# Attention results moved from tile to tile on the chip, and a new order of combination and weight splitting

## What was changed

The 256 own rows no longer pass through DRAM. Sixteen far moves, two near moves and eight mid moves carry them from `att_part` straight to `late.parts`, a tile that lives on into the mixed stage; it lies over memory that the halo steps read, so all these moves stand behind the halo stores. SyncE moves the far rows of tile 1, GpSimd those of tile 2. Only the 2 halo rows still go through DRAM. In the mixed stage ScalarE and VectorE begin with the combination of tile 1, and the four splits of the main weights stand between later steps; the extra activation that loaded the Sqrt table ahead is gone.

```diff
         SPREADS = HEADS + 4
         SPREAD_FROM = 1
         SPLIT_FROM = NEAR_STEPS + WEIGH + 2
+
+        def far_moves(queue, t, done):
+
+            rows = FAR_Q // 2
+            for h in range(HEADS):
+                first = h * FAR_Q + t * rows
+                queue.dma_start(late.parts[:, t, 2 * HEADS + h], part[first:first + rows, FAR_AT:, h % 2]).then_inc(done, DMA)
 
         @block.sync
         def _(sp):
...
             sp.wait_ge(ahead.state_stored, 2 * DMA)
             sp.dma_start(v_far[:, :, :], v.rearrange("(p r) d -> p r d", r=FAR)).then_inc(far_vals_loaded, DMA)
 
-            own = partial[:, HALO:QUERIES]
-            for two in range(BLOCKS // 2):
-                sp.wait_ge(summed_copied, PAIRS * (two + 1))
-                sp.dma_start(own[0, two * P:(two + 1) * P].rearrange("t h d -> t (h d)"),
-                             part[:, NEAR_AT + two * PAIRS:NEAR_AT + (two + 1) * PAIRS].rearrange("p s e d -> p (s e d)")).then_inc(stored, DMA)
+            sp.wait_ge(summed_copied, NEAR_STEPS)
             late.load_weights(sp, late.KC - late.SIDE, late.KC)
-            for two in range(MID // 2):
-                sp.wait_ge(summed_copied, NEAR_STEPS + PAIRS * (two + 1))
-                for b in range(2):
-                    sp.dma_start(own[1].rearrange("(q r) h d -> r q (h d)", r=MID)[2 * two + b],
-                                 part[b * QB:(b + 1) * QB, MID_AT + two * PAIRS:MID_AT + (two + 1) * PAIRS].rearrange("p s e d -> p (s e d)")).then_inc(stored, DMA)
+            sp.wait_ge(summed_copied, 2 * NEAR_STEPS)
             late.load_rows(sp)
             late.load_weights(sp, 0, late.KC - late.SIDE)
+            sp.wait_ge(summed_copied, FAR_STEP)
             sp.wait_ge(stats_ready, 1)
-            sp.wait_ge(summed_copied, FAR_STEP)
             for q in range(HALO):
                 for e in range(2):
                     sp.dma_start(partial[0, q, e::2], part[2 * q + e::TILE, HALO_AT, e]).then_inc(stored, DMA)
                     for b in range(1, NB):
                         sp.dma_start(partial[b, q, e::2], part[e::TILE, HALO_AT + 1 + (b - 1) * HALO + q, e]).then_inc(stored, DMA)
+            for two in range(BLOCKS // 2):
+                sp.dma_start(late.parts[:, two, 0:HEADS].rearrange("p h d -> p (h d)"),
+                             part[:, NEAR_AT + two * PAIRS:NEAR_AT + (two + 1) * PAIRS].rearrange("p s e d -> p (s e d)")).then_inc(stored, DMA)
+            for r in range(MID):
+                two, b = divmod(r, 2)
+                for t in range(2):
+                    from_rows = slice(b * QB + t * QB // 2, b * QB + (t + 1) * QB // 2)
+                    sp.dma_start(late.parts[r::MID, t, HEADS:2 * HEADS].rearrange("p h d -> p (h d)"),
+                                 part[from_rows, MID_AT + two * PAIRS:MID_AT + (two + 1) * PAIRS].rearrange("p s e d -> p (s e d)")).then_inc(stored, DMA)
             sp.wait_ge(stats_ready, 2)
             sp.wait_ge(summed_copied, N)
-            for h in range(HEADS):
-                sp.dma_start(own[2].rearrange("(q r) h d -> h q r d", r=FAR)[h], part[h * FAR_Q:(h + 1) * FAR_Q, FAR_AT:, h % 2]).then_inc(stored, DMA)
-            stores = BLOCKS // 2 + MID + 2 * HALO * NB + HEADS
-            sp.wait_ge(stored, stores * DMA)
+            far_moves(sp, 0, stored)
+            sp.wait_ge(stored, (BLOCKS // 2 + 2 * MID + 2 * HALO * NB + HEADS) * DMA)
+            sp.wait_ge(stored_by_pool, HEADS * DMA)
 
         @block.gpsimd
         def _(pool):
             for tile in (q_halo, q_far):
                 nc.gpsimd.memset(tile[:, :, :, :], 0.0).then_inc(cleared, 1)
+            pool.wait_ge(stats_ready, 2)
+            pool.wait_ge(summed_copied, N)
+            far_moves(nc.gpsimd, 1, stored_by_pool)
 
         @block.tensor
         def _(pe):
...
         self.turned_at = self.turned_end - 2 * turned_bytes
         self.turned_hi, self.turned_lo = (keep.over(n, [P, self.tiles, SIDE, P], F32R, self.turned_at + i * turned_bytes)
                                           for i, n in enumerate(("side_turned_hi", "side_turned_lo")))
+        HEADS = self.AW // HEAD
+        self.parts_at = self.turned_at - (self.tiles - 1) * len(BRANCHES) * HEADS * ROW * 4
+        self.parts = keep.over("parts", [P, self.tiles - 1, len(BRANCHES) * HEADS, ROW], F32, self.parts_at)
         self.order = [*range(self.KC - SIDE, self.KC), *range(self.KC - SIDE)]
         self.gain, self.gain_cols, self.gain_loaded = keep.sb("gain", [P, self.KC]), gain_cols, keep.sem("gain_loaded")
         self.end = LATE_AT + (self.KC + self.tiles) * self.D * 4
...
-        part = st.sb("part", [P, TILES, NB * HEADS, ROW])
+        part = [st.sb("halo_part", [P, NB * HEADS, ROW])[:, :, :], *(late.parts[:, t] for t in range(TILES - 1))]
-        spare = part.rearrange("p t b d -> p t (b d)")
+        spare = [a.rearrange("p b d -> p (b d)") for a in part]
...
 
         @block.sync
         def _(sp):
-            for t in ORDER:
-                if t:
-                    row = HALO + (t - 1) * P
-                    src, dst = partial[:, row:row + P], part[:, t]
-                else:
-                    sp.wait_ge(part_cleared, 1)
-                    src, dst = partial[:, 0:HALO], part[P - HALO:P, t]
-                sp.dma_start(dst.rearrange("p (b h) d -> p b (h d)", b=NB), src.rearrange("b p h d -> p b (h d)")).then_inc(part_loaded[t], DMA)
+            sp.wait_ge(part_cleared, 1)
+            sp.dma_start(part[0][P - HALO:P].rearrange("p (b h) d -> p b (h d)", b=NB), partial.rearrange("b p h d -> p b (h d)")).then_inc(part_loaded, DMA)
             sp.dma_start(resid[:, :, :], late.x.rearrange("(n p) d -> p n d", p=P)).then_inc(input_loaded, DMA)
             for f in range(up.RING):
                 tile, src, loaded = up.load(f)
...
                 for src, blocks, cols in x_parts(t):
                     nc.scalar.copy(ahead.x_hi[:, blocks, cols], src).then_inc(x_hi_ready, 1)
 
+            def weigh_branches(t):
+                act.wait_ge(drop_ready, PLACE[t] + 1)
+                nc.scalar.activation(weight[:, t], drop[:, t], ACT.Exp, scale=-1.0).then_inc(weight_ready, 1)
+
+            weigh_branches(1)
+            weigh_branches(2)
             act.wait_ge(late.gain_loaded, DMA)
-            for k in range(MAIN):
-                split_weights(k)
-            for i, t in enumerate(ORDER):
-                act.wait_ge(drop_ready, i + 1)
-                nc.scalar.activation(weight[:, t], drop[:, t], ACT.Exp, scale=-1.0).then_inc(weight_ready, 1)
-            act.wait_ge(weight_ready, 1)
-            nc.scalar.activation(warm[:, :], weight[:, ORDER[0], 0, 0:1], ACT.Sqrt)
+            split_weights(0)
+            split_weights(1)
+            weigh_branches(0)
+            split_weights(2)
             normalise(1)
             split_rows(1)
+            split_weights(3)
             normalise(2)
             split_rows(2)
             normalise(0)
...
                                                ALU.mult, ALU.subtract).then_inc(w_lo_ready, 1)
 
             def by_branch(t):
-                return part[:, t].rearrange("p (b h) d -> p b h d", b=NB)
+                return part[t].rearrange("p (b h) d -> p b h d", b=NB)
 
             def drops(t):
                 least = by_branch(t)[:, :, :, 0]
-                dve.wait_ge(part_loaded[t], DMA)
                 if t == 0:
+                    dve.wait_ge(part_loaded, DMA)
                     dve.wait_ge(part_cleared, 1)
                 link(nc.vector.tensor_tensor(top[:, t], least[:, 0], least[:, 1], ALU.min))
                 link(nc.vector.tensor_tensor(top[:, t], top[:, t], least[:, 2], ALU.min))
...
                     nc.vector.tensor_tensor(ahead.x_lo[:, blocks, cols], src, ahead.x_hi[:, blocks, cols].bitcast(F32), ALU.subtract)
 
             dve.wait_ge(late.gain_loaded, DMA)
-            for k in range(MAIN):
-                split_weights(k)
-            for t in ORDER:
+            for t in ORDER[:-1]:
                 drops(t)
             combine(1)
+            drops(0)
             invert(1)
+            split_weights(0)
+            split_weights(1)
             combine(2)
             split_rows(1)
             invert(2)
+            split_weights(2)
+            split_weights(3)
             combine(0)
             split_rows(2)
             invert(0)
...
-    partial = scratch("branch_results", [NB, QUERIES, HEADS, ROW])
+    partial = scratch("branch_results", [NB, HALO, HEADS, ROW])
```

More of the change, by code:

```diff
@@ L1494, in attention @@
         q_far = st.sb("q_far", [P, PAIRS, FAR, 2 * FAR_Q])
+        halo_values_at = nc.sbuf_base
         v_halo_near, v_halo_mid = st.sb("v_halo_near", [HALF_KEYS, 2, VALS]), st.sb("v_halo_mid", [HALF_KEYS, 2, HALO, VALS])
+        assert halo_values_at <= late.parts_at, (halo_values_at, late.parts_at)
         assert nc.sbuf_base <= late.turned_at and late.turned_end <= late.w_hi_at <= ahead.masked_at, (nc.sbuf_base, late.turned_at)
@@ L1564, in attention @@
```

(18 more changed lines are left out.)

## The computation

```python
def dilated_branch(q, k, v, rel_bias, window, dil):
    """Causal dilated window attention: query t sees t, t-dil, ..., t-window."""
    ...
    s = jnp.einsum('brcqhd,brckhd->brchqk', qb, kw).astype(jnp.float32) * (Dh ** -0.5)
    s = s + jnp.transpose(bias, (2, 0, 1))
    s = jnp.where(valid, s, NEG_INF)
    m = jnp.max(s, axis=-1, keepdims=True)
    e = jnp.exp(s - m)
    den = jnp.sum(e, axis=-1)
    o = jnp.einsum('brchqk,brckhd->brcqhd', e, vw.astype(jnp.float32))
    ...

def dilated_attention(q, k, v, rel_bias):
    # branches (window, dilation): (128, 1) near, (512, 4) mid, (2048, 16) far
    ...
    wts = jax.nn.softmax(jnp.stack(lses), axis=0)
    o = jnp.sum(wts[..., None] * jnp.stack(outs), axis=0)
    return o.reshape(B, S, H * Dh)

def reference(...):
    ...
    z = rms_norm(h, norm_attn_g[i]) @ w_in[i]
    y_attn = dilated_attention(q, k, v, rel_bias).astype(h.dtype)
    y_sgu = spatial_gating(...)
    y_ssm = s5_ssm(...)
    mix = jnp.concatenate([rms_scale(y_attn), rms_scale(y_sgu), rms_scale(y_ssm)], axis=-1) * branch_norm_g[i]
    h = h + mix @ w_out[i]
    h = h + conv_ffn(rms_norm(h, norm_ffn_g[i]), ...)
    ...
```

## Baseline

| what | value |
|---|---|
| time of the kernel, median of 3 runs | 660.72 us (660.35 to 731.6) |
| the profiled execution's own time | 663.97 us |
| its span on the slowest core (core 5) | 662.3 us; the cores take 650.8 to 662.3 us |
| busy over the span | PE 92%, DVE 69%, ACT 48%, POOL 5% |
| mean granted TensorE clock of core 5 | 0.967 |
| near issues on SyncE (L1601) | 2, 0.33 us each, the last at 343.0 us |
| mid issues on SyncE (L1607) | 4, 0.45 to 0.58 us each, the last at 358.1 us |
| halo issues on SyncE (L1615, L1617) | 12, 0.49 to 0.55 us each, from 363.8 to 370.3 us |
| combination of tile 1 on DVE (L2035 to L2043) | 391.86 to 395.97 us |
| DMA issues on GpSimd at 270 to 311 us (L1396 to L1439) | 0.54 to 0.80 us each |
| loads of `mixed_part` | two of 792 KB and one of 12.4 KB, 7.0 us to landing |
| first FFN matmul | at 429.35 us |

### Profiler output for the unedited kernel

One profiled execution on the slowest core, in us unless ns is written; L12 is line 12 of the kernel. 1 busy time (PEld: TensorE's weight loads), 2 busy tenths in 40 slices (PEclk: granted clock), 3 DMA queues, 4 the chain that ended last, 5 costly groups with the idle time before them and its releaser, 6 DMA issues. The chain is left out here.

```text
span 662.3 us, 11027 instructions; the slowest of 8 cores (650.8 to 662.3 us)
## 1 busy us (share of the span) xinstructions
PE 607.6 (92%) x4268; PEld 517.4 (78%) x4268; DVE 455.6 (69%) x997; ACT 318.4 (48%) x558; POOL 33.1 (5%) x58
## 2 busy tenths in 40 slices
PE   3999999998999999899599699699999999999893
PEld 3887788887888677678366477499999999999782
DVE  4889894888974678347378466779777777776313
ACT  5865322434345332122387755367565555663422
POOL 1000030000000000731100000000000000000000
PEclk9999899999999999989799889989999999999998
DMA  7863253431447233693585678093565566540001
GB/s 197 258 194 93 51 170 121 155 103 48 160 131 200 73 77 94 157 220 91 133 316 183 168 249 268 0 317 124 216 221 220 223 223 223 191 191 33 0 1 64
DMA packets 45560, 101.94 MB, mean 154 GB/s; under 512 B 12597, under 2 KB 18757, under 8 KB 42356
## 3 DMA queue, kind: packets, MB, share of 16 engines
q1 hardware_dynamic: 43300, 95.86, 45.2%
q0 software_dynamic: 2208, 5.38, 3.9%
HBM read 92.85 MB, written 10.17 MB: 156 GB/s over the span
## 5 line engine op out<-in xcount | busy, mean ns | idle before, releaser
L93 PE MATMUL ffn_bank<-tail_x_hi,tail_up_hi 128*128 128x258 f32 x352 | 100.4, 285 | 1.4 <-PEq L64 1.4
L95 PE MATMUL ffn_bank<-tail_x_hi,tail_up_lo 128*128 128x258 f32 x352 | 100.1, 284 | 0.0
L94 PE MATMUL ffn_bank<-tail_x_lo,tail_up_hi 128*128 128x258 f32 x352 | 99.9, 284 | 0.0
L990 ACT CAST proj_x_hi<-proj_x_raw 128x512 fp32r<-128x512 f32 (+1 forms) x72 | 43.4, 606 | 103.2 <-DMA proj_x_raw<-in_x_by_residue 102.8
L1133 DVE TENSOR_TENSOR proj_x_lo<-proj_x_raw,proj_x_hi 128x512 fp32r<-128x512 f32 (+1 forms) x72 | 48.3, 674 | 53.7 <-ACT proj_x_hi L990 40.0
L2165 DVE TENSOR_TENSOR tail_up_lo<-tail_up_lo_raw,tail_up_hi 128x2048 fp32r<-128x2048 f32 x22 | 50.4, 2290 | 32.4 <-ACT tail_up_hi L2161 32.4
L93 PE MATMUL proj_bank<-proj_x_hi,proj_w_hi 128*128 128x512 f32 (+1 forms) x160 | 62.7, 392 | 10.2 <-DVE proj_x_lo L1133 10.2
L93 PEld LDWEIGHTS ffn_bank<-tail_x_hi,tail_up_hi 128*128 128x128 f32 x352 | 67.6, 192 | 2.5 <-issue 1.8
L94 PEld LDWEIGHTS ffn_bank<-tail_x_lo,tail_up_hi 128*128 128x128 f32 x352 | 67.8, 193 | 0.7
L95 PEld LDWEIGHTS ffn_bank<-tail_x_hi,tail_up_lo 128*128 128x128 f32 x352 | 67.3, 191 | 0.0
L94 PE MATMUL proj_bank<-proj_x_lo,proj_w_hi 128*128 128x512 f32 (+1 forms) x160 | 60.2, 376 | 0.0
(11 more groups left out here) (373 smaller groups left out, 1376.9 us busy)
## 6 DMA issues: line engine op xcount, KB each, us to landing
tail_up_lo_raw<-in_ffn_w_up SPq DMA_DIRECT2D x22, 1024.0 KB, 7.6
proj_x_raw<-in_x_by_residue SPq DMA_DIRECT2D x64, 256.0 KB, 2.9
ffn_down_lo_raw<-in_ffn_w_down SPq DMA_DIRECT2D x22, 512.0 KB, 4.7
proj_w_raw<-in_w_in SPq DMA_DIRECT2D x24, 256.0 KB, 4.1
value_rows<-proj_v_rows SPq DMA_DIRECT2D x16, 260.0 KB, 4.3
att_v_far<-value_rows SPq DMA_DIRECT2D x1, 4160.0 KB
whole_w_out<-in_w_out SPq DMA_DIRECT2D x8, 512.0 KB, 8.4
ffn_gate_raw<-in_ple_w_gate SPq DMA_DIRECT2D x8, 512.0 KB, 6.0
```

The source lines that it names most:

```text
L93: pe.matmul(out, left[0], right[0], start=first, stop=False)
L94: pe.matmul(out, left[0], right[1], start=False, stop=False)
L95: return pe.matmul(out, left[1], right[0], start=False, stop=last)
L990: nc.scalar.copy(x_hi[:, slot, 0:width], x_raw[:, slot, 0:width]).then_inc(x_hi_ready, 1)
```

## Expected

It took attention to be bound by far stores level with VectorE's computation, and the next stage by TensorE's side rows. Terms +1.0 +1.9 -1.5 = +1.4 us gave 662 us, range 658 to 665.5.

## Measured

Change in run time: +1.0%.

| what | before | after |
|---|---|---|
| time, median | 660.54 us | 668.52 us |
| fastest run | 660.14 us | 665.77 us |
| ratio to before | 1 | 1.0104, 95% interval [1.0068, 1.0139] |

The change makes the kernel 1.0% slower, 6.9 us of 660.54. Some executions of every kernel are disturbed by a lower granted clock on some cores; the ratios leave these out, the medians above count them (660.35 and 667.09 us without), and the profiled execution of the changed kernel was one, on cores 2 to 5 (clock 0.918 to 0.928), in the feed-forward part (249 to 252 us there, 232 us on the other cores). Its rows are therefore shown for core 6 (659.0 us, clock 0.966), and the stages ahead of the feed-forward part are compared by the mean of all eight cores.

What follows compares the result with a forecast made beforehand.

Steps and rivals of the forecast that it cites:

- the two losses that were counted: Stage ahead of the mixed stage ending 1.0 us later, and the last low weight making TensorE start 1.9 us later.
- The data path did not bound the kernel: End of attention: far stores land at 380.9 us, level with VectorE's end at 381.1, so cheaper stores alone bring nothing.
- The combination would be early without use: Mixed stage: combination of tile 1 ends 5.8 us into the stage instead of 13.7, without use.
- The last low weight would be late by 1.9 us against the start before: Mixed stage: last low weight ready at 21.7 us; TensorE needs it at 19.0, began at 19.8 before: plus 1.9 us.
- Minus 1.5 us: Mixed stage's end: queue clears some 5 us sooner, gain row no longer holds VectorE for 2.5 us: minus 1.5 us.
- The stage would end 1.0 us later: End of attention: near and mid moves in SyncE's queue delay the far issues, landed at 382: plus 1.0 us.
- The feed-forward part only moved along: Feed-forward part, behind the mixed stage: it is TensorE's own work and only moves along, with no term in the sum.
- The fast end of the forecast, 658.5 us: Strongest other side: moves land before 381, low weights finish by 19 us, only the gain stays; faster by over 2%: 0.01.

## Review

### Why the prediction was wrong

The prediction was a little slower, 662 us with a range up to 665.5. The kernel took 668.52 us, a ratio of 1.0104 or 6.9 us more. The direction was right, and so was the mechanism of the two losses that were counted. Behind the main product a gain was counted where the kernel lost time, and so the size was wrong.

**The main cause** is that two of the four low weights were put behind the combination of tile 2. TensorE, which needs all four for its first main product, idled 2.56 us for them, and the granted clock fell to half on six of eight cores. Together this made the mixed stage 3.2 us longer than before (49.3 against 46.1 us, from its first product to the first feed-forward product). With just these two splits moved ahead of the combination of tile 2 (and one high weight a step sooner), and the rest of the change left as it was, the mixed stage took 45.2 us and the kernel 662.35 us, a ratio of 1.0000 [0.9979, 1.0020] to the kernel before, which took 663.05 us on the same chip.

- **The data path did not bound the kernel: right.** The round trip through DRAM was said to be hidden, since the stores were level with VectorE's last work and TensorE had side rows to multiply. The stores were even ahead: no row gives the 380.9 us at which they were said to land, and in the trace of the kernel before, on core 5, their last packet had moved by 379.0, while VectorE ended at 381.1. On six of the eight cores the next stage began 1.28 us behind VectorE's end, the least distance in any of the kernels. With the moves on the chip, near and mid moves on GpSimd and the mixed stage in its old order, the kernel took 663.31 us, a ratio of 1.0006 [0.9983, 1.0029] to 662.95 us before: removing the round trip brings nothing that can be measured.
- **The combination would be early without use: right.** It begins with the stage, 8 us sooner. From the start of the mixed stage to the feed-forward part it takes 45.2 us with the combination first (low weights in time) and 45.0 us with all weights first.
- **The last low weight would be late by 1.9 us against the start before: right in its mechanism, a bit small.** The first main product came 21.7 us into the stage, as forecast; before it was 19.4 in the mean of the cores, not the 19.8 of core 5. That is 2.4 us.
- **"Minus 1.5 us", because VectorE would no longer wait for the load of the gain row: this is the step that failed.** The wait was gone indeed, but from the first main product to the feed-forward part it took 27.6 us instead of 26.7, not 1.5 less. Two things were wrong. The 2.5 us of waiting that were read from core 5 of the kernel before were the largest of eight; the cores waited 0.6 to 2.5 us, 1.7 in the mean, so the gain was smaller: in the four kernels in which the clock held, this stretch took 25.8 to 26.0 us instead of 26.7, 0.7 to 0.9 us less. And the sum took TensorE's idling for its own length only. Around the end of the 2.56 us the clock was granted at 0.50 for 3.4 us on six of the eight cores. With eleven idle products in the gap, which leave the main product as late as it was, the part behind it took 25.8 us instead of 27.6. So a loss of 1.8 us stood against a gain of 0.9, where a gain of 1.5 had been counted and no loss. The Trainium skill has this in "TensorE: Matmul & The Clock Gate", section "What's actually happening": a clock gate sets the array's rate by how busy it has been recently. The trace agrees on six of the eight cores, with 0.50 granted behind the idling.
- **The stage would end 1.0 us later: right in its mechanism, too small.** The distance from VectorE's last side split to the first matmul of the next stage went from 1.4 to 3.7 us, that is 2.3. Part of this is a slip in the sum: from the last halo issue at 370.3 us, two near moves at 0.33 us and eight mid moves at 0.5 lead to 375.0 and not to 374, and the far moves at 0.5 to 0.6 then to 379.0 to 379.8, so that by its own prices the term was 1.4 to 2.2 us. The prices were low as well. I had priced the mid moves at 0.5 us as they were when they went to DRAM, and the far ones at 0.5 to 0.6, where the eight far stores took 0.64 each (5.12 us). Within the chip SyncE took 0.58 us for one near move on most cores, 0.63 to 0.93 for one mid move and 0.66 to 0.77 for one far move of half the rows (means of a core). With near and mid moves on GpSimd the distance was 1.6 us.

In sum: 2.3 us at the change of stage, 2.4 us of a later main product and 0.9 us behind it (1.8 of clock less 0.9 of gain row) make 5.6 of the 6.9 us; attention itself took 0.5 us more in the trace. The feed-forward part only moved along, as forecast: some 232 us before and, on cores 0, 1, 6 and 7, after. (The fast end of the forecast, 658.5 us for the gain of 1.5 us alone, was also a slip: 660.7 less 1.5 is 659.2.) What the change of stage costs in the time is not settled to a fraction of a us: moving the near and mid moves to GpSimd took 2.4 us off the time in the one order (1.0104 to 1.0067) and 0.7 in the other (1.0017 to 1.0006), and the intervals overlap in both.

### What to carry to other kernels

When steps of an engine are put in a new order, list for each consumer the last thing that it needs and when it needs it. An input of the engine that bounds the kernel must not stand behind work that this engine needs only later, however early the first piece comes. Price an idle gap of TensorE at its length plus what follows at half clock; here a gap of 2.56 us cost 1.6 to 1.8 us more in the mean of the cores, and gaps of up to 0.9 us at the same place cost no clock. A transfer's place in its issuing queue counts like its length: transfers that wait for the last result should find the queue empty, if another engine sits idle.

### What the runs showed that was not expected

- SyncE took longer to issue these moves from one tile to another than the stores of the same rows to DRAM. A near transfer of 264 KB took 0.33 us to issue to DRAM and 0.52 to 0.58 us to the tile on most cores. Mid moves took 0.63 to 0.93 us each (5.07 to 7.43 us for eight), where stores of twice the rows took 0.45 to 0.58. GpSimd issued the same eight in 4.22 us on core 1, 0.53 each. The Trainium skill calls the hardware path of SyncE the one with faster setup ("DMA: Bandwidth & Descriptors", section "SWDGE vs HWDGE vs iDMA"). Taken as the time of issue, the trace does not agree for these moves, and the measurement decides.
- The clock's fall depends on more than the length of the gap. Cores 1 and 4 of the changed kernel idled 2.58 and 2.56 us like the others and kept full speed behind it (26.4 and 26.5 us to the feed-forward part); the other six had 2.55 to 2.57 us and lost it. Waits of up to 0.9 us before the first main product cost no clock on any core. One thing tells the cores apart. Every core also runs at half clock for a time near the start of the mixed stage, behind the idling at the change of stage. In the three traces with the gap of 2.56 us (24 cores), the seven cores on which this first stretch had ended by 3.6 us into the stage kept their clock at the gap, and the 17 on which it ended at 3.8 us or later lost it. No run shows why.
